# Router products in four groups of output partitions, and the last norm in the other residual block

**Profiler page.** The page is one execution under the profiler, slowest core; times in us unless marked ns, Lnnn a source line. Parts: engine busy times, 40 slices in busy tenths (PEclk is TensorE's granted clock), DMA queues, the critical chain, the costliest instruction groups (busy, mean ns, idle before and its releaser), DMA issues.

```text
span 1153.4 us, 14583 instructions; the slowest of 8 cores (1094.4 to 1153.4 us)
## 1 busy us (share of the span) xinstructions
PE 773.1 (67%) x4982; PEld 431.5 (37%) x4982; DVE 450.6 (39%) x1061; ACT 371.1 (32%) x586; POOL 235.9 (20%) x253
## 2 busy tenths in 40 slices
PE   1168989999834898999886933085636568693552
PEld 0134545564412444444344521043424335452431
DVE  1023313556622454643545425133313334341546
ACT  2054545425791143524335131111111112120312
POOL 1501021010002002001050120442404244204520
PEclk9579989999976998999998876587858788796756
DMA  9998995644019601509049685249979899854486
GB/s 203 149 182 141 116 153 64 108 58 57 20 38 196 161 1 40 121 5 152 4 84 137 94 102 77 55 102 172 205 167 179 156 165 179 177 179 127 127 272 219
DMA packets 143346, 142.65 MB, mean 124 GB/s; under 512 B 16898, under 2 KB 129410, under 8 KB 141602
## 3 DMA queue, kind: packets, MB, share of 16 engines
q0 software_dynamic: 100224, 74.29, 44.8%
q1 hardware_dynamic: 43042, 67.35, 22.5%
HBM read 153.69 MB, written 36.42 MB: 165 GB/s over the span
## 4 chain that ended last, share of the span: by engine, by line
PE 40%; DMA 30%; issue 9%; DVE 9%; POOL 4%; ACT 4%; another core or an unknown queue 3%; DVEq 0%; SPq 0%; ACTq 0%; POOLq 0%
PE ps_all L383 15%; DMA xsb<-h2rows,idt 12%; DMA x2s<-xb 5%; DMA ring<-w_ada 5%; PE ps_all L637 4%; PE ps_all L583 4%; DMA w1b<-w_in 4%; PE ps_all L493 3%; PE ps_all L453 3%; PE ps_all L608 2%; POOL xsb L1433 2%; PE ps_all L620 2%; PE ps_all L557 2%; PE ps_all L567 2%
## 5 line engine op out<-in xcount | busy, mean ns | idle before, releaser
L383 PE MATMUL ps_all<-hT,w1b 128*128 128x448 bf16 (+1 forms) x800 | 152.6, 350 | 10.4 <-ACT hT L694 8.7
L383 PE MATMUL ps_all<-hT,wg 128*128 128x448 bf16 (+1 forms) x640 | 124.7, 349 | 15.9 <-ACT sg L771 13.4
L608 PE MATMUL ps_all<-identB,xsb 104*128 104x104 bf16 x512 | 40.6, 249 | 121.9 <-DMA xsb<-h2rows,idt 111.6
L383 PEld LDWEIGHTS ps_all<-hT,w1b 128*128 128x128 bf16 x800 | 78.3, 100 | 75.6 <-issue 17.9
L1410 POOL DMA_INDIRECT slotid<-tok,six x38 | 36.7, 966 | 322.9 <-DVE six L1189 176.6
L867 ACT ACTIVATE yrow<-ps_all 104x512 bf16<-104x512 f32 x64 | 38.0, 597 | 172.2 <-PE ps_all L637 171.9
L383 PEld LDWEIGHTS ps_all<-hT,wg 128*128 128x128 bf16 x640 | 62.0, 99 | 70.1 <-issue 21.6
L583 PE MATMUL ps_all<-merged,wo 128*128 128x448 bf16 (+1 forms) x320 | 70.7, 379 | 19.4 <-issue 14.6
L608 PEld LDWEIGHTS ps_all<-identB,xsb 104*128 104x128 bf16 x512 | 34.6, 119 | 130.0 <-issue 127.9
L1288 DVE COPY hE<-ps_all 128x832 bf16<-128x832 bf16 x64 | 36.5, 588 | 116.4 <-PE ps_all L608 90.5
L1433 POOL DMA_INDIRECT xsb<-h2rows,idt x64 | 70.2, 1098 | 50.7 <-issue 16.2
(11 more groups left out here) (214 smaller groups left out, 1203.2 us busy)
## 6 DMA issues: line engine op xcount, KB each, us to landing
yslots<-yrow SPq DMA_DIRECT2D x16, 832.0 KB
ring<-w_ada POOLq DMA_DIRECT2D x24, 512.0 KB, 13.1
wA<-w POOLq DMA_DIRECT2D x16, 512.0 KB, 15.6
wB<-w POOLq DMA_DIRECT2D x16, 512.0 KB, 20.8
wC<-w POOLq DMA_DIRECT2D x16, 512.0 KB, 27.5
xs<-xT SPq DMA_DIRECT2D x4, 1792.0 KB, 16.4
xb<-xT SPq DMA_DIRECT2D x4, 1792.0 KB, 10.0
x2s<-xb SPq DMA_DIRECT2D x8, 896.0 KB, 16.6
```

Of the source, the lines that this page charges most:

```text
L383: x = pe.matmul(PS(b, P.n), wt[:, kc, j * 128:(j + 1) * 128], hT[P.idx][:, kc, :], start=(kc == 0), stop=(kc == NDC - 1))
L608: x = pe.transpose(pv[:, j * CAP + t * TP:j * CAP + (t + 1) * TP], xsb[s][:, t, (2 * q + j) * 128:(2 * q + j + 1) * 128], identB[0:TP, 0:TP])
```

**Old kernel.**

| | us |
|---|---|
| median of three runs | 1152.32 |
| lowest and highest | 1140.55, 1162.56 |
| the profiled execution, its time | 1154.98 |
| the profiled execution, its span (slowest core, core 5) | 1153.4 |
| spans of the other cores | 1094.4 to 1141.2 |

**Computes.**

```python
x = x + gt1 * (merged @ w_o)
h2 = _rmsnorm(x, norm2_g) * (1 + sc2) + sh2
x = x + gt2 * _hier_moe(h2, ...)

# in _hier_moe, for each token t
gl = t @ w_group + b_group                # 4 group logits, top-1
el = t @ w_expert + b_expert              # 16 expert logits, top-2 in the group
a = silu(t @ w1[e]) * (t @ w3[e]) * combine[e]
y = sum over e of a @ w2[e]
```

**Modification.**

- The router's weights are padded with zeros from 20 to 32 columns for each slice (in DRAM and in `wr_sb`). The product of slice `kc` is written to partitions `32 * (kc % 4)` to `+ 31` of the bank, so that slices 0 to 3 start four sums and slices 4 to 7 end them. TensorE waits for each slice of h2 right ahead of its product.
- `LT` has 128 partitions. The turning product takes all of them, against four identities of 32 one below the other (`C_I32`, already in `cst`), and so adds the four sums.
- In the last pass the norm's result goes to `xb[0]` (`xh(P)`), and no longer waits for the store of `xb[1]`. In the other passes it stays in its block, with the wait.
- In the last pass the sample tokens of all 8 slices are handled after the eight scalings by three operations on 128 x 512 elements (`apply2s`, through `gbig`), and the eight casts follow these. In the other passes the order of scalings and casts is unchanged.

```diff
-        wr_sb = al("wr_sb", [128, NDC, 20], F32)
+        wr_sb = al("wr_sb", [128, NDC, 32], F32)
...
-        gtmp = al("gtmp", [128, 64], F32)
+        gbig = al("gbig", [128, NDC, 64], F32)
+        gtmp = gbig[:, 0, :]
...
-        LT = al("LT", [20, PW], F32, off=aE + 28672)
+        LT = al("LT", [128, PW], F32, off=aE + 28672)
...
+        def xh(P):
+
+            return xb[0] if P.sample else xb[1 - P.idx % 2]
...
-                on.wait_ge(ad, ("h2", P.idx, 7))
                 if P.sample:
-                    on.wait_ge(vd, ("h2s", 7))
+                    on.wait_ge(vd, "h2s")
                 for kc in range(NDC):
-                    x = pe.matmul(ps_all[0:20, b, 0:P.n], wr_sb[:, kc, :], xb[1 - P.idx % 2][:, kc, 0:P.n], start=(kc == 0), stop=(kc == NDC - 1))
+                    on.wait_ge(ad, ("h2", P.idx, kc))
+                    p0 = 32 * (kc % 4)
+                    x = pe.matmul(ps_all[p0:p0 + 32, b, 0:P.n], wr_sb[:, kc, :], xh(P)[:, kc, 0:P.n], start=(kc < 4), stop=(kc >= 4))
...
-                    x = pe.matmul(ps_all[0:rows, b, ti * 20:(ti + 1) * 20], LT[:, c0:c0 + rows], identF[0:20, 0:20], start=True, stop=True)
+                    x = pe.matmul(ps_all[0:rows, b, ti * 20:(ti + 1) * 20], LT[:, c0:c0 + rows], cst[:, C_I32:C_I32 + 20], start=True, stop=True)
...
             def apply2(P, dc):
-                i, n, npr = P.idx, P.n, P.npr
-                x_ = xb[1 - i % 2]
+                i, npr = P.idx, P.npr
                 on.wait_ge(ad, ("exp2", i))
                 on.wait_ge(vd, "gsc2")
-                on.wait_ge(landed("x2st", i, dc // 4), 0)
-                dve.scalar_tensor_tensor(x_[:, dc, 0:npr], x_[:, dc, 0:npr], gsc2[:, dc, 0:1], rb[:, 0:npr], ALU.mult, ALU.mult).then_inc(*vd.mark(("t2", i, dc)))
-                if P.sample:
-                    xs2 = x_[:, dc, npr:n]
-                    on.wait_ge(vd, ("h2s", dc - 1) if dc else ("x2s", 7))
-                    step(dve.tensor_tensor(gtmp[:], xs2, rb[:, npr:n], ALU.mult))
-                    after()
-                    step(dve.tensor_tensor(v3(gtmp[:]), v3(gtmp[:]), bc_seq(gsc2[:, dc, 1:NQ]), ALU.mult))
-                    after()
-                    dve.tensor_tensor(v3(xs2), v3(gtmp[:]), bc_seq(modT[:, 3 * 8 + dc, 1:NQ]), ALU.add).then_inc(*vd.mark(("h2s", dc)))
-                if dc >= 1:
-                    cast(P, dc - 1)
-                if dc == NDC - 1:
-                    cast(P, dc)
+                if not P.sample:
+                    on.wait_ge(landed("x2st", i, dc // 4), 0)
+                dve.scalar_tensor_tensor(xh(P)[:, dc, 0:npr], xb[1 - i % 2][:, dc, 0:npr], gsc2[:, dc, 0:1], rb[:, 0:npr], ALU.mult, ALU.mult).then_inc(*vd.mark(("t2", i, dc)))
+
+            def apply2s(P):
+
+                n, npr = P.n, P.npr
+                on.wait_ge(vd, ("x2s", 7))
+                step(dve.tensor_tensor(gbig[:], xb[1 - P.idx % 2][:, :, npr:n], rb[:, npr:n].unsqueeze(1).to_broadcast([128, NDC, n - npr]), ALU.mult))
+                g4 = gbig[:].rearrange("p c (j s) -> p c j s", s=NSEQ_S)
+                after()
+                step(dve.tensor_tensor(g4, g4, gsc2[:, :, 1:NQ].unsqueeze(2).to_broadcast([128, NDC, TS, NSEQ_S]), ALU.mult))
+                after()
+                dve.tensor_tensor(xh(P)[:, :, npr:n].rearrange("p c (j s) -> p c j s", s=NSEQ_S), g4, modT[:, 24:32, 1:NQ].unsqueeze(2).to_broadcast([128, NDC, TS, NSEQ_S]), ALU.add).then_inc(*vd.mark("h2s"))
...
             for dc in range(NDC):
                 apply2(P, dc)
+            apply2s(P)
+            for dc in range(NDC):
+                cast(P, dc)
             logits_ev(P)
```

More of the change, by code:

```diff
@@ L131, in program @@
     w_o_d = din("w_o", [D, D])
-    wr_d = din("wr", [128, NDC * 20])
+    wr_d = din("wr", [128, NDC * 32])
     w1_d = din("w1", [NE, D, DE])
@@ L786, in h2 @@
                 on.wait_ge(vd, ("t2", P.idx, dc))
-                xs = xb[1 - P.idx % 2][:, dc, 0:P.npr]
+                xs = xh(P)[:, dc, 0:P.npr]
                 act.activation(out=xs, in_=xs, func=AF.Identity, bias=mod_scalar(3, dc), scale=1.0).then_inc(*ad.mark(("h2", P.idx, dc)))
@@ L791, in logits_ev @@
                 on.wait_ge(mm, ("rt", P.idx))
-                act.activation(out=LT[:, 0:P.n], in_=ps_all[0:20, ring.bank["rt", P.idx], 0:P.n], func=AF.Copy).then_inc(*ad.mark(("LT", P.idx)))
+                act.activation(out=LT[:, 0:P.n], in_=PS(ring.bank["rt", P.idx], P.n), func=AF.Copy).then_inc(*ad.mark(("LT", P.idx)))
             def rows_ev(P):
@@ L1049, in x2_ev @@
                     on.wait_ge(vd, ("x2s", m - 1))
-                    step(dve.tensor_tensor(v3(gtmp[:]), v3(bk[:, npr:n]), bc_seq(modT[:, 2 * 8 + m, 1:NQ]), ALU.mult))
+                    step(dve.tensor_tensor(v3(gtmp), v3(bk[:, npr:n]), bc_seq(modT[:, 2 * 8 + m, 1:NQ]), ALU.mult))
                     after()
-                    dve.tensor_tensor(x_[:, m, npr:n], x_[:, m, npr:n], gtmp[:], ALU.add).then_inc(*vd.mark(("x2s", m)))
+                    dve.tensor_tensor(x_[:, m, npr:n], x_[:, m, npr:n], gtmp, ALU.add).then_inc(*vd.mark(("x2s", m)))
             def cast(P, dc):
@@ L1056, in cast @@
                 if P.sample:
-                    on.wait_ge(vd, ("h2s", dc))
-                dve.tensor_copy(h2T[:, dc, 0:P.n], xb[1 - P.idx % 2][:, dc, 0:P.n]).then_inc(*vd.mark(("cast", P.idx, dc)))
+                    on.wait_ge(vd, "h2s")
+                dve.tensor_copy(h2T[:, dc, 0:P.n], xh(P)[:, dc, 0:P.n]).then_inc(*vd.mark(("cast", P.idx, dc)))
             def apply2(P, dc):
-                i, n, npr = P.idx, P.n, P.npr
-                x_ = xb[1 - i % 2]
+                i, npr = P.idx, P.npr
@@ L1240, in beside @@
                             apply2(B, s - N2_APPLY)
+                            if s > N2_APPLY:
+                                cast(B, s - N2_APPLY - 1)
+                            if s == N2_APPLY + NDC - 1:
+                                cast(B, NDC - 1)
                         elif s == N2_LTR:
@@ L1328, in combine_ev @@
                         on.wait_ge(vd, ("x3s", m - 1))
-                        step(dve.tensor_tensor(v3(gtmp[:]), v3(bk[:, npr:n]), bc_seq(modT[:, 5 * 8 + m, 1:NQ]), ALU.mult))
+                        step(dve.tensor_tensor(v3(gtmp), v3(bk[:, npr:n]), bc_seq(modT[:, 5 * 8 + m, 1:NQ]), ALU.mult))
                         after()
-                        dve.tensor_tensor(x_[:, m, npr:n], x_[:, m, npr:n], gtmp[:], ALU.add).then_inc(*vd.mark(("x3s", m)))
+                        dve.tensor_tensor(x_[:, m, npr:n], x_[:, m, npr:n], gtmp, ALU.add).then_inc(*vd.mark(("x3s", m)))
             combine_ev(PASSES[0])
@@ L1688, in dense_vector @@
                             on.wait_ge(dvd, ("x", u, m - 1) if m else ("x", u - 1, 7))
-                            dve.tensor_tensor(v3(gtmp[:]), v3(bk[:, npr:n]), bc_seq(modT[:, 5 * 8 + m, 1:NQ]), ALU.mult).then_inc(*dvd.mark(("g", u, m)))
+                            dve.tensor_tensor(v3(gtmp), v3(bk[:, npr:n]), bc_seq(modT[:, 5 * 8 + m, 1:NQ]), ALU.mult).then_inc(*dvd.mark(("g", u, m)))
                             on.wait_ge(dvd, ("g", u, m))
-                            x = dve.tensor_tensor(dX[:, m, npr:n], dX[:, m, npr:n], gtmp[:], ALU.add)
+                            x = dve.tensor_tensor(dX[:, m, npr:n], dX[:, m, npr:n], gtmp, ALU.add)
                         x.then_inc(*dvd.mark(("x", u, m)))
@@ L1804, in _prep_inputs @@
     wr = np.concatenate([g("w_group")[0], g("w_expert")[0]], axis=1)
-    wr_l = np.ascontiguousarray(wr.reshape(8, 128, 20).transpose(1, 0, 2).reshape(128, 160))
+    wr_l = np.zeros((128, 8, 32), f32)
+    wr_l[:, :, :20] = wr.reshape(8, 128, 20).transpose(1, 0, 2)
+    wr_l = wr_l.reshape(128, 256)
     cst = np.zeros((128, NC_), f32)
```

**Forecast.** TensorE was busiest between about 380 and 700 us, and DMA bound the expert stage. Terms 23.5 + 9.2 + 5.3 + 2.0 - 0.3 = 39.7 us, taken from 1154.98, gave 1115 us, range 1108 to 1121.

**After the run.** Run time went down by 3.3%.

| | us |
|---|---|
| changed kernel, median of four runs | 1108.14 (1101.11 to 1116.97) |
| kernel before, median of four runs | 1147.63 (1140.55 to 1162.56) |
| ratio | 0.967, 95% interval 0.960 to 0.973 |
| profiled execution after, its time | 1111.43 |

The account below looks back on a forecast made before the run.

Parts of the forecast that it names:

- no overlap: Rival: router products in different groups never overlap; 33.0 us gained, 1122 us, counted inside the forecast's chance of 0.62.
- the high sum: Upper sum of gains, 44 us, taken off the lowest earlier run to give 1097 us as the low end.
- The four routers, 23.5 us: Routers of passes 0 to 3: waits by slice and four groups end them 20.2 to 26.9 us earlier; middle taken.
- the side-by-side end: Passes 0 to 3: all but the last product gone when slice 7 comes; four routers end 26.9 us earlier.
- Groups abreast or one after the other: Router products in passes 0 to 3: side by side gains 26.9 us, one after the other 20.2 us.
- The old wait as the larger part: Passes 0 to 3: most gain comes from the unused wait for slice 7, without side-by-side work; 20.2 us.
- Seven more waits per pass: Waits between router products in TensorE's queue: they pass while the product before still runs.
- Store wait, 9.2 us on core 5: Last pass: the norm writes to the other block and no longer waits for the store of x2; 9.2 us gained.
- Samples, 5.3 us: Last pass: 24 small sample operations become 3; scalings and samples take 5.7 instead of 11.0 us, 5.3 us gained.
- Last router, 2 us: Last pass's router, 7.17 us before: between a loss of 1.4 and a gain of 5.0 us; gain 2 us taken.
- Paid back: Rival: cores reach the DMA-bound expert stage sooner and closer together, so half the gain is lost; 1135 us, chance 0.22.
- records longer than 0.4 us: Sign that the forecast is wrong: router records grow longer than 0.4 us at full clock.

Follow-up runs that it names:

- every norm elsewhere: Changed kernel with the norm results of passes 1 to 3 also written to other memory, so only pass 0 waits for its store; ratio 0.956, 1105.06 us.
- the run with the old wait: Changed kernel with TensorE again waiting for slice 7 of h2 ahead of the first router product, four groups kept; ratio 0.977, 1125.45 us.
- the router edits alone: Kernel before with four partition groups and waits by slice; last pass keeps its block, store wait and small sample operations; ratio 0.973, 1126.83 us.

**Why the prediction came out as it did.**

The forecast of 1115 lay 7 us above the median, which stands at the low edge of its own range of 1108 to 1121. Its sum of 39.7 us was made on a profiled execution of 1154.98; the later runs of the kernel before put its median at 1147.63, and from there the same sum gives 1107.9. That this meets the measured median is in part luck: the sum was made on one core, its terms came out otherwise, as below, and on the mean of the cores the first expert starts 33.1 us sooner. Its range is a little off by its own terms, too. The two ends are 46.1 and 33.0 us, which give 1109 to 1122, so "no overlap" lies just outside and not inside it, and the "44 us of the high sum" are 46.1. A group of the last norm is 1.38 us by the earlier trace rows, not 1.42. Term by term:

**The four routers, 23.5 us: mis-sized, and a wait was left out.** From arrival to end the four routers took 48.6 us a core before and 22.1 after. These 26.6 us are the side-by-side end (26.9 on core 5 by the forecast), not the middle that I took. On the mean nearly all of it moved along: the passes are 25.3 us shorter. The step "all of them move with it, as VectorE and ScalarE had nothing else to do" still missed something. VectorE had the store of x2 to wait for, in passes 1 to 3 too: 14.6 us a core before, 17.7 after (19.7 in the second execution of the changed kernel, whose passes are 20.2 us shorter). I had read the store's wait in the last pass alone. How much of the gain it takes does not come out core by core: routers less growth of this wait give 0.9 to 44.1 us on the eight cores, whose passes are 18.7 to 33.5 us shorter. The kernel with every norm elsewhere, without these waits, has passes another 23.4 us shorter on cores 4 to 7.

**The clock.** That a TensorE which does not stand ahead of the router keeps the fast level held: on core 5 the granted clock in the routers of passes 1 and 2 was 0.79 and 0.78 before and is 1.00 now.

**Groups abreast or one after the other.** I found nothing in the trace nearer to one end; the run with the old wait has the answer, 1.71 us against 6.20. The Trainium skill (TensorE: Matmul & The Clock Gate, Part 3, Packing small matmuls) gives 2.38 times for three column groups, and the traces agree with it: 3.6 times for four, for float32 products of two records each. Of the drain between tiling modes (the Trainium skill, TensorEngine Tiling, Key Properties) the trace leaves room for little: on core 5 the router's first record starts 0.28 us after the last gate product, where gate products start 0.19 us apart, and the product behind the router starts 0.47 us after its last record, where records of a group start 0.38 us apart. That is 0.1 us at each border, and the kernel before has the same 0.48 us behind its router.

**The old wait as the larger part.** "The larger part needs no side-by-side work at all" held: with waits by slice alone the four routers take 28.9 us a core, 19.7 less than before (20.2 foreseen on core 5). But groups alone do about as much, 30.1 us, 18.5 less. Each half brings most of the 26.6 us of both. In the time, too, either half comes near the whole (0.973 and 0.977 against 0.967).

**Seven more waits per pass** do not quite "pass while the product before still runs": in the last pass they cost 0.33 us.

**Store wait, 9.2 us on core 5.** The mechanism was right, its price was that of the kernel before, on one of the two cores where it was largest. Put back into the changed kernel the wait costs 10.2 us on the mean, against 3.7 in the kernel before. Most of the growth, 4.5 us, comes from the bulk sample operations: without the small ones between the scalings, the second half of the store is waited for as well. The rest, 5.8 against 3.7, fits shorter passes that bring the norm to the store earlier, as in the router edits alone (5.3); that is argued, not shown, as the waits differ between executions.

**Samples, 5.3 us.** The three operations took 0.69 us each (0.70 foreseen), and the router started 5.80 us after the factor (5.8 foreseen). Taken back alone they cost 4.2 us, as the casts had moved too.

**Last router, 2 us.** It was 4.5 (7.17 to 2.69), and 4.0 on the mean of the cores: again the middle was taken where the side-by-side end, 5.0, came nearer.

**Paid back.** From the first expert to the end the mean grew by 1.5 us, against a limit of 10. The expert stage did move along. Its mechanism, transfers that meet, may be what cost the version with every norm elsewhere a part of its gain.

**Signs that were off.** The routers ended 1.05 us after slice 7, not 0.8. The first expert of core 5 began at 721.6, not near 711: this core came to its first router at 432.6 instead of 418.4 in that execution. The larger load of weights is not the reason: with the same weights this core came at 418.0 with the old wait and at 418.4 with every norm elsewhere. "Core 5 stays last" missed too; which core is last changes between executions. And "records longer than 0.4 us" was a badly chosen sign: the mean length of a record is 0.62 us with or without overlap. The other sign, starts closer than 0.37 us, came true.

**What to carry to other kernels.**

Let a consumer wait for each piece right ahead of its use, and fill unused output partitions with independent partial sums when a later product, needed anyway, can add them. Price a wait for a store in every pass where it stands, and again in the changed kernel: work taken out ahead of it, or between its halves, can turn into waiting for it. Undo parts of the whole as well as trying them alone: here two large parts add up, while the two halves of the router edit each bring most of what they bring together.

**What was unexpected of the hardware.**

- Float32 products in four column groups run abreast: 16 records in 1.71 us, against 6.20 in one group. Two groups sit between (4.57 against 2.69 in the last pass).
- Seven semaphore waits between products on TensorE cost 0.33 us together.
- Operations of 512 float32 elements with broadcast operands took 0.69 us, as the plain one of 528 did at 0.70.
